# Neighbourhood attention: keys tiled by grid columns, weights multiplied only for the queries that reach them; value weights in three slots

**Trace summary.** How to read it: one execution, slowest core, us unless ns; L and a number is a source line. 1 busy time by engine, 2 the same in 40 slices (tenths; PEclk the granted TensorE clock), 3 DMA queues, 4 the chain that set the end, 5 groups by cost and what they waited for, 6 DMA issues and landing times.

```text
span 1094.0 us, 14853 instructions; the slowest of 8 cores (1076.9 to 1094.0 us)
## 1 busy us (share of the span) xinstructions
PE 972.8 (89%) x4858; PEld 642.2 (59%) x4858; DVE 684.4 (63%) x920; ACT 466.4 (43%) x642; POOL 44.7 (4%) x88
## 2 busy tenths in 40 slices
PE   1489998999999986999989898999999999999875
PEld 0056676777777775778757655566655555543221
DVE  1464456867787788577553386778888888841001
ACT  1432244333333445141111466677777777730000
POOL 3000000000000000001100000000000000000000
PEclk9579998999999998999999988888899999999998
DMA  8989999899999874768999598899999999999995
GB/s 258 337 275 302 333 325 316 311 312 334 328 341 325 292 250 171 212 228 281 335 341 304 200 312 265 268 305 308 307 302 325 328 321 327 329 327 338 323 336 170
DMA packets 81313, 325.56 MB, mean 298 GB/s; under 512 B 9153, under 2 KB 9233, under 8 KB 72787
## 3 DMA queue, kind: packets, MB, share of 16 engines
q1 hardware_dynamic: 66359, 241.25, 67.6%
q0 software_dynamic: 10128, 69.34, 18.8%
q10 hardware_dynamic: 4752, 14.03, 3.9%
HBM read 320.50 MB, written 4.09 MB: 297 GB/s over the span
## 4 chain that ended last, share of the span: by engine, by line
PE 63%; DMA 14%; DVE 9%; SPq 6%; ACT 4%; issue 4%; ACTq 0%; DVEq 0%; POOLq 0%
PE ps L1045 21%; PE ps L740 8%; PE ps L855 6%; PE ps L741 4%; SPq L561 4%; PE ps L751 4%; PE ps L639 3%; DMA ada_ring<-in_ada_rest 3%; DVE ffn_work L1803 3%; DVE weight_low L1767 2%; DMA normed<-in_xT 2%; PE ps L595 2%; DMA last_slot<-in_stream 2%; PE ps L1020 2%; PE ps L1097 2%
## 5 line engine op out<-in xcount | busy, mean ns | idle before, releaser
L1045 PE MATMUL ps<-weight_high,ffn_in_high 128*67 128x512 f32 x352 | 144.7, 411 | 16.4 <-DVE weight_low L1767 16.4
L1767 DVE TENSOR_TENSOR weight_low<-late_normed,weight_high 128x1024 fp32r<-128x1024 f32 x117 | 138.2, 1220 | 10.4 <-ACT weight_high L1112 10.0
L1045 PE MATMUL ps<-weight_high,ffn_in_low 128*67 128x512 f32 x352 | 143.6, 408 | 0.0
L1045 PE MATMUL ps<-weight_low,ffn_in_high 128*67 128x512 f32 x352 | 143.4, 407 | 0.0
L1112 ACT ACTIVATE weight_high<-late_normed 128x1024 fp32r<-128x1024 f32 x117 | 120.7, 1059 | 30.0 <-PE ps L1045 29.7
L1547 DVE SCALAR_TENSOR_TENSOR ada_ring<-ada_ring,cond_rows 128x2048 f32<-128x2048 f32 x43 | 97.8, 2286 | 13.0 <-DMA ada_ring<-in_ada_rest 12.0
L1045 PEld LDWEIGHTS ps<-weight_high,ffn_in_high 128*67 128x67 f32 x352 | 50.9, 144 | 56.2 <-issue 26.1
L1045 PEld LDWEIGHTS ps<-weight_high,ffn_in_low 128*67 128x67 f32 x352 | 50.8, 144 | 34.4
L1803 DVE SCALAR_TENSOR_TENSOR ffn_work<-ps,ffn_conv,ffn_work 128x64 f32<-128x64 f32 x176 | 37.8, 277 | 50.5 <-ACT ffn_work L1113 48.2
L1767 DVE TENSOR_TENSOR weight_low<-late_halves,weight_high 128x1024 fp32r<-128x1024 f32 x55 | 65.0, 1220 | 6.8 <-ACT weight_high L1112 6.3
L1112 ACT ACTIVATE rows_to_turn<-ps 67x512 f32<-67x512 f32 (+4 forms) x44 | 25.9, 589 | 101.1 <-PE ps L1097 68.6
(11 more groups left out here) (294 smaller groups left out, 1916.5 us busy)
## 6 DMA issues: line engine op xcount, KB each, us to landing
late_normed<-in_stream SPq DMA_DIRECT2D x166, 512.0 KB, 8.1
ada_ring<-in_ada_rest POOLq DMA_DIRECT2D x43, 1024.0 KB, 9.6
late_halves<-in_stream SPq DMA_DIRECT2D x78, 512.0 KB, 7.6
spare_ring<-in_stream SPq DMA_DIRECT2D x44, 512.0 KB, 10.6
ada_third<-in_ada_rest POOLq DMA_DIRECT2D x21, 1024.0 KB, 9.7
projection_raw<-in_stream SPq DMA_DIRECT2D x36, 512.0 KB, 10.1
middle_ring<-in_stream SPq DMA_DIRECT2D x30, 512.0 KB, 10.2
weight_ring<-in_stream SPq DMA_DIRECT2D x26, 512.0 KB, 15.2
```

What stands on the lines that cost most here:

```text
L1045: ins = mm(ps[0:t.shape[2], u % 2, :], t[:, k, :], w[:, kk, :], start=(k == 0 and i == 0), stop=(k == KT - 1 and i == 2))
L1767: tt(w_lo[:, n % SPLIT_D, :], slot(T_OUT + n), w_hi[:, n % SPLIT_D, :].bitcast(F32), ALU.subtract).then_inc(lo_ok, 1)
```

**Starting point.**

- median of 3 runs: 1092.31 us (1089.72 to 1093.28)
- profiled execution: its own time: 1095.61 us
- profiled execution: span of the slowest core (core 2): 1094.0 us
- spans of the 8 cores: 1076.9 to 1094.0 us
- TensorE busy: 972.8 us (89%)
- VectorE busy: 684.4 us (63%)
- ScalarE busy: 466.4 us (43%)
- HBM read: 320.50 MB, 297 GB/s over the span
- chain of waits that ended last: TensorE 63%, DMA 14%, VectorE 9%

**Task.**

```python
GRID_W, NA_KR, NA_KC = 64, 8, 16          # 512 tokens = 8 rows x 64 columns
def neighbourhood_attention(q, k, v, k_ctx, v_ctx, rpb):
    ...
    col_idx = jnp.clip(cols - kc // 2, 0, GRID_W - kc)[:, None] + jnp.arange(kc)[None, :]
    ...
        s_loc = jnp.einsum('bqhd,brqchd->bhqrc', qr, kn).astype(jnp.float32) * scale + bias
        s_ctx = jnp.einsum('bqhd,bkhd->bhqk', qr, k_ctx).astype(jnp.float32) * scale
        p = jax.nn.softmax(jnp.concatenate([s_loc.reshape(B, H, GRID_W, n_loc), s_ctx], axis=-1), axis=-1)
        return (einsum('bhqrc,brqchd->bqhd', p_loc, vn) + einsum('bhqk,bkhd->bqhd', p_ctx, v_ctx))

h = h + g1 * (concat([mla, mlstm, neighbourhood]) @ w_out)
h = h + g2 * conv_ffn(rmsnorm(h, norm2_g) * (1 + sc2) + sh2, ...)      # sc2, sh2, g1, g2: ada_mod of the condition
return rmsnorm(h, final_norm_g)
```

**Patch.** Keys of the latent grid are put in four blocks of 16 columns by 8 rows rather than in four runs of 128 tokens: the sum of the token halves is written in that order, the scores and bias of the neighbourhood heads are put in that order, and the last sum of `weigh_ml` writes the mLSTM weights in it. In steps 0 to 15 a block is multiplied only for the queries whose window reaches it (25, 31, 31 and 24 of the 66 of each head); the two context tiles keep all queries, and come first. The two halo queries change places in the neighbourhood heads, so that those of a block lie together. The value weights of steps 0 to 15 get a third place, in memory that is free once the decay sums are turned. The mLSTM scores, the exponentials of the decay weights and the turns move to later steps. The adaLN tiles of VectorE are spread in another way: one more before the mLSTM weights, none between them rather than six, then 6, 3 and 6 rather than 4, 2 and 5.

```diff
+V_PLACE = (0, 1, 0, 1, 2, 0, 1, 2)
+V_MORE = [c for c, s in enumerate(V_PLACE) if s == 2]
...
+    if c in V_MORE[:1]:
+        return SUMS_TURN // KQ - 1
+    if c < NA_SLOTS:
+        return max(o for o in range(c) if V_PLACE[o] == V_PLACE[c])
     if c < NA_SLOTS + 2:
-        return c - 2
+        return max(o for o in range(NA_SLOTS) if V_PLACE[o] == c - NA_SLOTS)
     return c - RING_V if c >= NA_SLOTS + RING_V else NA_SLOTS - 1
...
-FOR_VALUES, FOR_LAST_KEY, FOR_KEYS = 4, 5, 9
+BLOCK = GRID_W // LATT
+assert BLOCK * LATT == GRID_W and ROWS <= NA_KR and OWN == GRID_W
+
+
+def seats(i):
+
+    at = [min(max(t - 1, 0), GRID_W - 1) for t in range(EXT)]
+    first = [min(max(c - NA_KC // 2, 0), GRID_W - NA_KC) for c in at]
+    near = [t for t, c in enumerate(first) if c < BLOCK * (i + 1) and c + NA_KC > BLOCK * i]
+    assert near == list(range(near[0], near[-1] + 1))
+    return slice(near[0], near[-1] + 1)
+
+
+def by_columns(ap):
+
+    return ap[:, 0:SEQ].rearrange("p (r b c) -> p b r c", r=ROWS, b=LATT)
+
+
+def in_blocks(ap):
+
+    return ap[:, 0:SEQ].rearrange("p (b r c) -> p b r c", r=ROWS, b=LATT)
...
+EXT_ORDER = ((slice(1, EXT - 1), slice(1, EXT - 1)), (slice(0, 1), slice(EXT - 1, EXT)), (slice(EXT - 1, EXT), slice(0, 1)))
+FOR_VALUES, FOR_LAST_KEY, FOR_KEYS = 5, 6, 10
 STORED = [len(range(s, N_NK + N_MK - 1, 2)) for s in range(2)]
-ML_SCORES, SUMS_TURN, SUMS_PICK = (1, 8, 10, 12), 4, 6
-ML_TURNS = (9, 11, 13, 15)
+ML_SCORES, SUMS_TURN, SUMS_PICK, DECAY_AT = (1, 10, 12, 14), 4, 6, 10
+ML_TURNS = (12, 13, 14, 15)
...
+            return v_more[:, :] if c in V_MORE else v_ring[:, V_PLACE[c], :]
...
+                    ins = nc.tensor.transpose(ps[:, b + i // 4, i % 4 * P:(i % 4 + 1) * P], summed_tokens(n)[:, i * P:(i + 1) * P], ident[:, :])
...
+                order = range(KEYT) if g else [*range(LATT, KEYT), *range(LATT)]
+                for i in order:
+                    to, weights = ps[:, 4 + n % 2, 0:GROUP], heads_turned[g][:, i, :]
+                    if g == 0 and i < LATT:
+                        to, weights = (t.rearrange("p (h t) -> p h t", t=EXT)[:, :, seats(i)] for t in (to, weights))
+                    ins = mm(to, hn[:, k, i * P:(i + 1) * P], weights, start=(i == order[0]), stop=(i == order[-1]), skip_group_check=True)
                 ins.then_inc(tok_done, 1)
...
+                if u < OWN_U - 1:
+                    ins = go(own[:, WT * u:WT * (u + 1), :].rearrange("p m t -> p (m t)"), ps[:, turn_bank(u), 0:WT * WIDE], ACT.Copy)
+                else:
+                    frm = ps[:, turn_bank(u), 0:WT * WIDE].rearrange("p (m t) -> p m t", t=WIDE)[:, :, 1:1 + EXT]
+                    for to_t, frm_t in EXT_ORDER:
+                        ins = go(own[:, WT * u:WT * (u + 1), 1:1 + EXT][:, :, to_t], frm[:, :, frm_t], ACT.Copy)
+                ins.then_inc(own_read, 1)
...
+                elif c in V_MORE[:1]:
+                    act.wait_ge(sums_turned, 1)
...
-                if n == SUMS_PICK + 1:
+                if n == DECAY_AT:
...
-                if n == SUMS_PICK + 2:
+                if n == DECAY_AT + 1:
...
-                tt(x[:, k, :], x_lo[:, k, :].bitcast(F32), x_hi[:, k, :].bitcast(F32), ALU.add).then_inc(x_sum, 1)
+                if n >= 1:
+                    dve.wait_ge(x_sum, n)
+                lo_k, hi_k, to = x_lo[:, k, :].bitcast(F32), x_hi[:, k, :].bitcast(F32), summed_tokens(n)
+                tt(in_blocks(to), by_columns(lo_k), by_columns(hi_k), ALU.add)
+                tt(to[:, SEQ:TOK], lo_k[:, C_CTX:COLS], hi_k[:, C_CTX:COLS], ALU.add).then_inc(x_sum, 1)
...
-                stt(na_p[:, u, :], bank2(2 * (u % 2), EXT), NA_SCALE, na_p[:, u, :], ALU.mult, ALU.add).then_inc(s_dve, 1)
+                seen = bank2(2 * (u % 2), EXT)
+                for i in range(LATT):
+                    to = in_blocks(na_p[:, u, :])[:, i]
+                    stt(to, by_columns(seen)[:, i], NA_SCALE, to, ALU.mult, ALU.add)
+                stt(na_p[:, u, SEQ:TOK], seen[:, SEQ:TOK], NA_SCALE, na_p[:, u, SEQ:TOK], ALU.mult, ALU.add).then_inc(s_dve, 1)
...
             ada(t + 1)
+            ada(t + 2)
+            t += 1
...
-                stt(W[:, h, :], W[:, ML_H + h, :], den_abs[:, ML_H + h:ML_H + h + 1], W[:, h, :], ALU.mult, ALU.add).then_inc(p_ok, 1)
+                to, share = ml_blocks(h), den_abs[:, ML_H + h:ML_H + h + 1]
+                for i in range(LATT):
+                    stt(in_blocks(to)[:, i], by_columns(W[:, ML_H + h, :])[:, i], share, by_columns(W[:, h, :])[:, i], ALU.mult, ALU.add)
+                stt(to[:, SEQ:TOK], W[:, ML_H + h, SEQ:TOK], share, W[:, h, SEQ:TOK], ALU.mult, ALU.add).then_inc(p_ok, 1)
 
             for u in range(U_ML, U_MLA):
                 weigh_ml(u)
-                if u < U_MLA - 1:
-                    ada(t)
-                    ada(t + 1)
-                    t += 2
-            for _ in range(4):
+            for _ in range(6):
...
-            for _ in range(2):
+            for _ in range(3):
...
-            for _ in range(5):
+            for _ in range(6):
...
-    a["na_bias"] = bias
+    blocks = key.reshape(ROWS, LATT, BLOCK).transpose(1, 0, 2).reshape(-1)
+    bias[:, :, 0:SEQ] = bias[:, :, blocks]
+    a["na_bias"] = bias[[EXT - 1, *range(1, EXT - 1), 0]]
```

More of the change, by code:

```diff
@@ L296, in build_program @@
     late_h, late_x, late_l = at("late_halves", P, LATE_H, SLOT), at("late_normed", P, LATE_X, SLOT), at("last_slot", P, LATE_E, SLOT)
+    first_sum = nc.alloc_sbuf_tensor_at("first_summed_tokens", [P, TOK], F32, offset=ground + PLAN["weight_ring"][0] + 3 * TOK * BYTES)
+    v_more = nc.alloc_sbuf_tensor_at("more_values", [P, SLOT], F32, offset=ground + PLAN["middle_ring"][0] + (RING_M - 1) * SLOT * BYTES)
     v_ring, v_third, z = at("value_ring", P, 2, SLOT), at("third_values", P, ML_W), at("mixed_tokens", P, 2, GROUP)
@@ L425, in shift_at, with summed_tokens, ml_blocks @@
         return WT * (k // FIRST_K) + k % FIRST_K
+    def summed_tokens(n):
+        return first_sum[:, :] if n == 0 else x[:, TURN_K[n - 1], 0:TOK]
+    def ml_blocks(h):
+        return rows_sb[0:EXT, :, :].rearrange("p s c -> p (s c)")[:, 0:TOK] if h == 0 else W[:, ML_H + h - 1, :]
     def value_place(c):
         if c < NA_SLOTS:
-            return v_ring[:, c % 2, :]
+            return v_more[:, :] if c in V_MORE else v_ring[:, V_PLACE[c], :]
         s = (c - NA_SLOTS) % RING_V
@@ L434, in values_loaded @@
     def values_loaded(c):
[L436 to L439, removed]
+        s = V_PLACE[c] if c < NA_SLOTS else (c - NA_SLOTS) % RING_V
+        return v_ld[s], 16 * (V_PLACE[:c].count(s) + 1 + (0 if c < NA_SLOTS else (c - NA_SLOTS) // RING_V))
     def turn_bank(u):
@@ L758, in turn_tokens @@
             def turn_tokens(n):
-                k = TURN_K[n]
                 b = 4 + 2 * (n % 2)
@@ L770, in turn_tokens @@
                 for i in range(KEYT):
-                    c0 = i * P if i < LATT else C_CTX + (i - LATT) * P
-                    ins = nc.tensor.transpose(ps[:, b + i // 4, i % 4 * P:(i % 4 + 1) * P], x[:, k, c0:c0 + P], ident[:, :])
+                    ins = nc.tensor.transpose(ps[:, b + i // 4, i % 4 * P:(i % 4 + 1) * P], summed_tokens(n)[:, i * P:(i + 1) * P], ident[:, :])
                 ins.then_inc(xt_done, 1)
@@ L838, in turn @@
                         pe.wait_ge(sums_ok, 2)
-                b, weights = (2 * (u % 2), na_p) if kind == "na" else (7, W)
+                b = 2 * (u % 2) if kind == "na" else 7
                 for i in range(KEYT):
-                    ins = nc.tensor.transpose(ps[:, b, i * EXT:(i + 1) * EXT], weights[:, h, i * P:(i + 1) * P], ident[0:EXT, 0:EXT])
+                    weights_h = na_p[:, h, :] if kind == "na" else ml_blocks(h)
+                    ins = nc.tensor.transpose(ps[:, b, i * EXT:(i + 1) * EXT], weights_h[:, i * P:(i + 1) * P], ident[0:EXT, 0:EXT])
                 ins.then_inc(t_done, 1)
@@ L853, in mix_tokens @@
                     pe.wait_ge(tok_ok, n - 1)
-                for i in range(KEYT):
-                    ins = mm(ps[:, 4 + n % 2, 0:GROUP], hn[:, k, i * P:(i + 1) * P], heads_turned[g][:, i, :], start=(i == 0), stop=(i == KEYT - 1))
+                order = range(KEYT) if g else [*range(LATT, KEYT), *range(LATT)]
[4 more added lines that the diff above has]
+                    ins = mm(to, hn[:, k, i * P:(i + 1) * P], weights, start=(i == order[0]), stop=(i == order[-1]), skip_group_check=True)
                 ins.then_inc(tok_done, 1)
@@ L1185, in own_by_features @@
                 act.wait_ge(own_turn, u + 1)
-                go(own[:, WT * u:WT * (u + 1), :].rearrange("p m t -> p (m t)"), ps[:, turn_bank(u), 0:WT * WIDE], ACT.Copy
-                   ).then_inc(own_read, 1)
+                if u < OWN_U - 1:
[5 more added lines that the diff above has]
+                ins.then_inc(own_read, 1)
             high_of(FIRST_U)
@@ L1289, in load_values @@
```

(10 more changed lines are left out.)

**Effect.** Slower: a run takes 1.0% more time than it did.

| | before | after |
|---|---|---|
| median of 5 runs each | 1092.31 us | 1107.08 us (from 1104.23) |
| ratio | | 1.0102, 95% interval 1.0053 to 1.0152 |
| profiled execution: own time, span of its slowest core | 1095.61, 1094.0 us (core 2) | 1107.08, 1105.5 us (core 4) |
| median span of the 8 cores in it | 1085.7 us | 1097.5 us |
| TensorE busy | 972.8 us | 955.8 us |

The change makes the kernel about 1% slower (1.0102 x 1092.31 = 1103.5 us), although TensorE is busy for 17 us less. The ratio leaves disturbed runs out, so it is the better measure than the two medians.

A forecast was written before the change was run, and what follows sets the result against it. Steps 0 to 15 were taken as TensorE-bound, the latent packs as waiting for DMA-bound adaLN tiles. An 8 us lead against 12.7 us for four more tiles gave +4 us: 1096 us, range 1084 to 1104.

The forecast's parts named there:

- the lead: Steps 0 to 15, TensorE: 14.4 us saved, less about 2 and 4 us, so step 16 starts some 8 us earlier.
- the gate: Latent packs' wait for VectorE's row maximum behind a DMA-bound adaLN tile: moves from 551 to about 555 us.
- the floor of a narrow tile: Steps 0 to 15: four of six tiles fall from 0.445 to 0.22 us, bounded by the load; 0.9 us per step.
- the price of the tiles: Full DMA stretch before the latent packs' row maximum: four more adaLN tiles at 331 GB/s need 12.7 us.
- two waits: Token steps: waits for the second pair's value weights and the later mLSTM weights, 4 us together.
- The finer pieces on VectorE: VectorE before the steps: finer pieces cost about 2 us, by estimate.
- The strongest way to the other side: Before the row maximum: idle DMA and earlier refill keep most of 8 us; kernel near 1085; over 0.3% faster given 0.30.

**Why the forecast had the right sign and too small a size.**

The forecast was 1096 us, +4, with a range of 1084 to 1104 us. By the ratio the kernel came to 1103.5 us, +11, just inside the upper end; that it is inside owes more to the width of the range than to the sum, since one of its two main terms, the lead, was much too large.

**The main cause.** The changed kernel is slower, 1.0102 times the time before (1.0053 to 1.0152), because its VectorE, the engine that also consumes 1 MB tiles of adaLN weights from a ring of three slots, takes no such tile from 472 to 506 us (slowest core), while it waits for and makes the mLSTM weights, and 15 rather than 11 between them and the first row maximum of the latent packs, for which TensorE waits. With all three slots full no load was issued, so the DMA engines moved 48 GB/s in a stretch of 30 us where they had moved 272; the 4.6 MB missing after 75 us were then loaded at 337 GB/s, the limit at which DMA already ran, which takes 13.7 us. The row maximum came 131.5 us after the first token step instead of 120.5. Put alone into the old kernel, this spread of the tiles moved it to 132.8 us. That kernel as a whole took 1.0225 times the time (1.0112 to 1.0337), more than the gate explains; in its profiled execution the slowest core was already 16 us late when the steps began, where nothing had been changed.

**Right: the gate.** The forecast said that the latent packs (the scores of the latent attention) wait for a row maximum on VectorE that stands behind a DMA-bound adaLN tile, and that the lead of the token steps would be lost there. TensorE's wait at that place grew from 3.1 to 12.2 us. A run with three of the 15 tiles moved ahead of the mLSTM weights, nothing else, had the maximum 6.4 us earlier (125.1 us, median of 8 cores); the time of that whole kernel was too scattered to be told from the changed one's.

**Right: the floor of a narrow tile.** A tile of 96 to 124 columns was forecast at 0.22 us, from query matmuls with 66 columns, and a step at 0.9 us less. The six tiles went from 2.67 to 1.76 us, 0.91 less, which is two of 0.44 and four of 0.22. The Trainium skill, page TensorE: Matmul & The Clock Gate, section LDWEIGHTS, has a weight load take its columns divided by 1.2 in ns, 107 ns for 128. Each float32 matmul shows two loads, by that an estimated 214 ns, and the measured spacing of 0.22 us agrees. That it is the load, and no other fixed cost, that sets this floor was not tested by a run.

**Right, nearly: the price of the tiles.** Four more tiles behind the weights were put at 12.7 us. From the end of the mLSTM weights to the row maximum it was 49.2 us with 11 tiles (501.7 to 550.9 us on core 2) and 63.2 us with 15 (505.8 to 569.0 us on core 4): 14.0 us. Over all cores and kernels it was 49 to 51 us (medians) with 11 tiles, 56 with 12 and 63 to 65 with 15.

**Wrong: the term of the lead.** The forecast took 14.4 us of saved TensorE time, less about 6 us, and credited 8 us of lead against the 12.7, for a sum of +4 us. In the medians of the cores step 16 started only 3.4 us earlier (74.8 to 71.4 us after step 0), the query product behind it 1.9 us (77.6 to 75.7), and the mLSTM weights ended 2.7 us earlier (71.5 to 68.8); on the two cores just named they ended 1.3 us earlier (71.9 to 70.6 us). With 14.0 - 1.3 = 12.7 us in place of 12.7 - 8 = 4.7, the gate is where it was measured for that pair; the median of the cores is 11.0 us. The lead was eaten ahead of step 16 by two waits, which the forecast had put at 4 us in all, and by a lower clock after them, which it had put at nothing. The third of the eight loads of value weights still has to wait until its place, the first, is used up, and then took 15.7 us, where it had taken 12.2 before: TensorE waited 8.1 us for it rather than 1.8 (0.9 to 4.2 us by core with full-width tiles in the otherwise changed kernel). And the exponentials were moved to step 10, which left VectorE idle for 11.65 us and then made TensorE wait 3.1 us for turns. Behind the first wait the two products up to the next step took 4.6 us instead of 2.6, at a granted clock of 0.58, and behind the second TensorE lost 1.4 us in the same way. On these two cores that is 6.3 + 2.0 + 3.1 + 1.4 = 12.8 us, and the saving of 16 x 0.91 = 14.6 us less 12.8 is the 1.8 us that the query product there came earlier. The finer pieces on VectorE, forecast at 2 us ahead of the steps, also stand in the mLSTM weights, where they cost 0.5 us for each of four heads.

**Not foreseen: a late step costs as much as late tiles.** With the new spread and the old steps the maximum stayed at 130.8 us; with the old spread and the new steps it was 132.2 us, since six tiles then stood between mLSTM heads that had started 7 us later, and TensorE waited 11.4 us for their turns. Only with both put back did it come to 124.5 us, and the kernel to 1.0043 (1.0005 to 1.0081). That is still not faster than before, with 14.6 us less of work in the sixteen steps. Its mLSTM weights end 74.3 us after step 0 rather than 71.5, with 0.5 us more of VectorE for each head; the waits that its trace shows are 6.8 us for the third load of value weights and 5.3 us for mLSTM turns. That these make up the whole rest was not tested.

**Not foreseen: a slower clock behind the gate.** The stretch from the row maximum to the output projection took 68.6 us rather than 66.3. After its 12.2 us wait TensorE ran at a granted clock of 0.50, its lower level of 1.2 GHz, and the first pack's scores took 2.9 us longer, from 571.41 to 578.01 us where they had run from 553.32 to 556.98.

**The strongest way to the other side** that was named, an idle DMA ahead of the full stretch that lets the gate keep the lead, did not happen: with the ring full and VectorE taking nothing from it, the free DMA moved 48 GB/s.

**What to carry to other kernels.**

A side job that streams its data through a small ring uses bandwidth only as fast as the consuming engine empties the ring. Before its pieces are moved out of an engine's way, count the bytes that each stretch can still load: what an idle DMA does not move is paid later at full share, and here four more tiles of 1 MB behind the weights cost 14 us, while the weights themselves had come only 3 us earlier. When a stage on one engine is made shorter, look at once for the first load and the first partner engine that it now reaches too early; here the wait for one load that TensorE had already waited for took back 6 of 14.6 us.

**What the hardware showed beyond what was expected.**

TensorE's granted clock fell to its lower level after the wait of 11 to 15 us at the gate on all 8 cores of the changed kernel. After a short wait it fell on some cores and not on others. The stretch behind the gate in the changed kernel (core 4, from 571.41 us the first pack runs), and in the kernel before (core 2, its pack runs from 553.32 us):

```profile
566.00:575.00 9.00, 3.59 (x6) 1.66 (x7) 6.32 (x8) 1.27 (x3) 1.06 (x2) 0.50 1.00 348
...
585.00:600.00 15.00, 15.00 (x70) 10.05 (x69) 7.79 (x12) 3.81 (x9) 0.53 (x1) 1.00 0.91 314
```

```profile
553.00:562.00 9.00, 8.68 (x38) 5.77 (x39) 6.94 (x10) 2.10 (x7) 0.62 (x2) 1.00 0.99 344
```

The matmuls of the pack, after and before:

```profile
571.41 2.00 PE L635 MATMUL ps<-kv_latent,latent_queries 128*99 128x512 f32 x2 [12.16 <-ACT probs L1156]
```

```profile
553.32 1.07 PE L595 MATMUL ps<-kv_latent,latent_queries 128*99 128x512 f32 x2 [3.13 <-ACT probs L1113]
```

But the length of the wait alone does not tell the two apart. In the kernel before, the same two matmuls took 2.00 us on cores 0 and 6 after waits of 3.30 and 3.08 us, and 1.07 us on the other six after 2.78 to 3.35 us. In the changed kernel the same turns after the same wait, on core 4, then on core 1:

```profile
506.11 0.90 PE L880 MATMUL ps<-ident,decay_weights 66*128 66x66 f32 x6 [2.63 <-DVE decay_weights L1784]
```

```profile
493.38 0.56 PE L880 MATMUL ps<-ident,decay_weights 66*128 66x66 f32 x6 [2.63 <-DVE decay_weights L1784]
```

The granted clock on core 4 was 0.62 there, and 0.58 behind its 8.1 us wait for the value weights:

```profile
464.00:469.00 5.00, 4.81 (x24) 4.43 (x25) 2.66 (x5) 0.00 (x0) 0.00 (x0) 0.58 0.85 351
505.00:508.00 3.00, 1.89 (x12) 1.92 (x13) 3.00 (x6) 0.50 (x1) 0.00 (x0) 0.62 0.04 15
```

So a wait can cost more than its own length: 2.0 us behind the one for the value weights and 2.9 us in the first pack, on core 4. In the median of the cores 2.3 us more were spent on the same work between the gate and the output projection; no run isolated how much of that is the clock.
